# Hybrid GLA / sliding-window trunk on eight cores: undecayed scan state, a projection in four column groups, later row passes of both norms, one mask operation, and three gate tiles held back

**Profile.** The page is one execution under the profiler, slowest core; times in us unless marked ns, Lnnn a source line. Parts: engine busy times, 40 slices in busy tenths (PEclk is TensorE's granted clock), DMA queues, the critical chain, the costliest instruction groups (busy, mean ns, idle before and its releaser), DMA issues.

```text
span 3288.1 us, 48057 instructions; the slowest of 8 cores (3268.2 to 3288.1 us)
## 1 busy us (share of the span) xinstructions
PE 3127.6 (95%) x15968; PEld 1444.2 (44%) x15968; DVE 1434.1 (44%) x2372; ACT 1582.2 (48%) x2836; POOL 996.0 (30%) x654
## 2 busy tenths in 40 slices
PE   7989999999999999999999999999999999999998
PEld 2434444444444444444444434444443444444443
DVE  2541345445254453543535444352434435253515
ACT  2555344545446355464545445454544545454452
POOL 2133212215122151131423326152432525242322
PEclk8779999999999999999999999999999999999999
DMA  9728984778858677686464736446463635546342
GB/s 191 195 78 183 220 279 132 205 183 218 223 158 212 192 196 210 179 219 177 160 222 154 225 115 217 138 157 212 141 219 120 224 116 183 183 152 214 127 162 87
DMA packets 91232, 590.15 MB, mean 179 GB/s; under 512 B 10624, under 2 KB 10896, under 8 KB 31120
## 3 DMA queue, kind: packets, MB, share of 16 engines
q1 hardware_dynamic: 76176, 483.73, 44.4%
q0 software_dynamic: 14816, 103.34, 16.7%
HBM read 582.89 MB, written 93.85 MB: 206 GB/s over the span
## 4 chain that ended last, share of the span: by engine, by line
PE 79%; ACT 8%; issue 5%; DVE 4%; DMA 1%; POOL 1%; ACTq 0%; DVEq 0%; POOLq 0%
PE ps L654 22%; PE ps L637 21%; PE ps L862 7%; PE ps L684 7%; PE ps L758 4%; PE ps L875 3%; PE ps L748 3%; PE ps L768 3%; PE ps L698 2%; ACT tmpa L1222 1%; ACT h L1271 1%; ACT xT L1258 1%; ACT ar L1411 1%; DMA ring<-ws 1%; PE ps L917 1%
## 5 line engine op out<-in xcount | busy, mean ns | idle before, releaser
L637 PE MATMUL ps<-xT,ring 128*128 128x512 bf16 x4096 | 960.1, 382 | 2.2 <-ACT xT L1258 2.2
L654 PE MATMUL ps<-ring,ar 128*128 128x512 bf16 x4096 | 949.3, 380 | 0.0
L637 PEld LDWEIGHTS ps<-xT,ring 128*128 128x128 bf16 x4096 | 398.0, 99 | 471.5 <-issue 30.6
L654 PEld LDWEIGHTS ps<-ring,ar 128*128 128x128 bf16 x4096 | 386.0, 98 | 458.0 <-issue 35.2
L1222 ACT ACTIVATE tmpa<-ps 128x512 f32<-128x512 f32 x512 | 301.9, 592 | 401.8 <-PE ps L637 401.2
L1505 POOL TENSOR_TENSOR h<-h,lnr_sb 128x1024 f32<-128x1024 f32 x128 | 316.3, 2471 | 437.5 <-ACT h L1271 350.6
L1508 POOL TENSOR_TENSOR h<-h,lnr_sb 128x1024 f32<-128x1024 f32 x128 | 313.2, 2447 | 18.6 <-POOL h L1505 0.4
L1531 POOL TENSOR_TENSOR ar<-ar,mask 128x512 bf16<-128x512 bf16 x128 | 147.7, 1154 | 549.0 <-ACT ar L1411 549.0
L684 PE MATMUL ps<-ring,xT 128*128 128x512 bf16 x1024 | 248.8, 387 | 36.4 <-ACT xT L1258 36.4
L1226 ACT ACTIVATE ar<-tmpa 128x512 bf16<-128x512 f32 x384 | 241.8, 630 | 36.2 <-ACT tmpa L1222 1.1
L862 PE MATMUL ps<-ring,xT 128*128 128x512 bf16 x1024 | 246.1, 387 | 9.7 <-DVE xT L1201 7.3
(11 more groups left out here) (132 smaller groups left out, 3430.6 us busy)
## 6 DMA issues: line engine op xcount, KB each, us to landing
ring<-wsb SPq DMA_DIRECT2D x354, 1024.0 KB, 6.9
lnr_sb<-lnr POOLq DMA_DIRECT2D x32, 1024.0 KB, 7.6
ring<-ws POOLq DMA_DIRECT2D x26, 1024.0 KB, 21.2
wsb<-ring SPq DMA_DIRECT2D x26, 1024.0 KB, 12.6
wsb<-ws POOLq DMA_DIRECT2D x23, 1024.0 KB, 13.1
h<-x SPq DMA_DIRECT2D x32, 512.0 KB, 20.5
hmid<-h SPq DMA_DIRECT2D x32, 512.0 KB, 8.3
h<-hmid SPq DMA_DIRECT2D x32, 512.0 KB, 12.8
```

The source lines that it names most:

```text
L637: ins = pe.matmul(ps[b][:], lhsT=wt[:, ((m % 4) * 8 + kc) * 128:((m % 4) * 8 + kc + 1) * 128], rhs=xT[c][:, kc, :], start=(kc == 0), stop= ...
L654: ins = pe.matmul(ps[b][:], lhsT=blk(c, kk)[:, tile_of(t)], rhs=wt[:, half_of(kc)], start=(kk == 0), stop=(kk == 31))
```

**Old kernel.**

| what | before |
|---|---|
| median of 3 runs | 3278.89 us (3278.76 to 3282.51) |
| profiled execution | 3289.71 us, its span on the slowest core 3288.1 us |
| granted TensorE clock, mean of each core | 0.979 to 0.990 |
| TensorE matmuls (PE) busy | 3127.6 us, 95% of the span |
| VectorE (DVE), ScalarE (ACT), GpSimd (POOL) busy | 1434.1, 1582.2, 996.0 us (44%, 48%, 30%) |
| one row pass on ScalarE (L1271); the two on GpSimd (L1505, L1508) | mean 1231 ns; 2471 and 2447 ns |
| one scaling of keys (L1351, 128x128), 128 of them | mean 390 ns |
| one copy of the state (L1384, 128x1024), 32 of them | mean 1040 ns |
| a mask on VectorE (L1187) and on GpSimd (L1531), 128x512, 128 of each | mean 423 and 1154 ns |

**Reference program.**

```python
# SEQ 4096, D_MODEL 1024, DEPTH 2, BATCH 8; bf16 matmul operands are allowed by the kernel
def gla_mixer(...):        # layer 0: 4 heads, key dim 128, value dim 256
    log_a = log_sigmoid(gk_low @ w_gk_up + b_gk) / 16          # gk_low = x @ (1024 x 16)
    # per chunk, bcum = cumsum(log_a), b_last = bcum at the chunk's end
    o_inter   = (q * exp(bcum)) @ state
    attn      = causal(q_i . k_j * exp(bcum_i - bcum_j))
    o         = o_inter + attn @ v
    new_state = exp(b_last) * state + (k * exp(b_last - bcum))^T @ v
    o = rms_norm(o) * norm_g * silu(r);  return o @ w_out

def swa_mixer(...):        # layer 1: 16 query heads, 4 key/value heads of 64, window 128
    pr  = exp(masked scores - m)                               # band of 2 x 128 keys per 128 queries
    out = pr / (sum(pr) + exp(sink - m)) @ v;  return out @ w_out + b_out

def reference(...):
    for i in range(2):
        h = layer_norm(alpha * h + mixer_i(h), ln1_g[i], ln1_b[i])
        h = layer_norm(alpha * h + relu(h @ w_up[i])**2 @ w_down[i], ln2_g[i], ln2_b[i])
        gate = sigmoid(h @ ple_w_gate[i] + ple_b_gate[i])
        h = h + gate * (p[i] @ ple_w_proj[i])
    return h
```

**Patch.**

- The running state is kept without the decay of the last chunk: the update multiplies by the chunk-before's decay, and the decay of the own chunk is applied while the state is copied to bf16 (`sb`, now four ScalarE operations of 128x256). The step `kt` goes; `kh` transposes the keys themselves.
- The projection to the 16 low-rank columns (`gkl`, 8 matmuls) is padded to 32 columns, and its 8 partial products go to four groups of 32 columns (two each); the four partial sums are added by the next matmul (`da`), whose contraction runs over 128 rows.
- The row passes `res` of the second norm come after the four transposes; those of the first norm come one by one between the output projections.
- Both halves of the score masks are done by VectorE in one operation over 128x1024; GpSimd has none.
- Some gaps of the weave change. The last seven gate steps of the last but one job (3 gate matmul groups and 4 projections) are taken out of the last MLP and put between the last norm and its transposes.

```diff
@@ input preparation
+    wgl = np.zeros((128, 8, 32), np.float32)
+    wgl[:, :, 0:16] = w_in[:, 3072:3088].reshape(8, 128, 16).transpose(1, 0, 2)
...
+    wgu = np.zeros((4, 32, 512), np.float32)
+    wgu[:, 0:16, :] = f(inp["gla_w_gk_up"][0])
...
@@ def post_steps(j):
-    for q in range(4):
-        out.append((("tr", j, 2, q), 0.5 if q else 4.0))
-        out.append((("res", j, 2, q), 0))
+    out += [(("tr", j, 2, q), 0.6 if q else 4.0) for q in range(4)]
+    out += [(("res", j, 2, 0), 0.4), (("res", j, 2, 1), 0.6), (("res", j, 2, 2), 1.5)]
     hand = layer_of(j) == 0
     for i in range(2 * NT):
-        out.append((("gt", j, i // 2, i % 2), 0.8 if i else 2.0))
+        out.append((("gt", j, i // 2, i % 2), 0.8 if i else 0.6))
+        if i == 1:
+            out.append((("res", j, 2, 3), 0))
@@ def tail_steps(j, last_half):
-    out += [(("res", j, 1, 0), 0), (("nrm", j, 1, 3), 0), (("res", j, 1, 1), 0)]
+    out.append((("nrm", j, 1, 3), 0))
     out += [(("tr", j, 1, q), 0.5 if q else 3.0) for q in range(4)]
-    out += [(("res", j, 1, 2), 0), (("res", j, 1, 3), 0)]
+    out.append((("res", j, 1, 3), 0))
@@ def wo_steps(j, t):
-        out.insert(1, (("nrm", j, 1, t - 1), 0))
+        out[1:1] = [(("nrm", j, 1, t - 1), 0), (("res", j, 1, t - 1), 0)]
@@ def scan0_steps(j):
-    out = [(("kt", j, 0), 0), (("ab", j, 0), 0.8), (("kh", j, 0), 0.8), (("kt", j, 1), 0), (("ab", j, 1), 0.6), (("kh", j, 1), 0.8)]
+    out = [(("kh", j, 0), 0.8), (("ab", j, 0), 0.8), (("kh", j, 1), 0.6), (("ab", j, 1), 0.8)]
...
-            out += [(("kt", j, t + 2), 0), (("ab", j, t + 2), 1.0), (("kh", j, t + 2), 0.4)]
+            out += [(("ab", j, t + 2), 1.0), (("kh", j, t + 2), 0.4)]
@@ def pre1_steps(j):
-    out += [(("q1", j, cc), 1.0) for cc in range(8)]
-    out += [(("k1", j, m), 1.0) for m in range(2)]
-    out += [(("v1", j, t), 0.8) for t in range(NT)]
+    out += [(("q1", j, cc), 0.9) for cc in range(8)]
+    out += [(("k1", j, m), 0.9) for m in range(2)]
+    out += [(("v1", j, t), 0.7) for t in range(NT)]
...
-            out.append((("sc", j, u, 0), 1.0))
+            out.append((("sc", j, u, 0), 1.2))
...
-                out.append((("nrm", j, 1, t - 1), 0))
+                out += [(("nrm", j, 1, t - 1), 0), (("res", j, 1, t - 1), 0)]
...
-            out.append((("sc", j, u, 1), 1.0))
+            out.append((("sc", j, u, 1), 1.1))
@@ def whole_order():
             side = side[1:]
+            side, held = side[:-8], side[-8:]
...
-    return out + [s for s, _ in post_steps(NJ - 1)]
+    last = [s for s, _ in post_steps(NJ - 1)]
+    at = last.index(("tr", NJ - 1, 2, 0))
+    return out + last[:at] + [s for s, _ in held] + last[at:]
@@ TensorE
                         for kc in range(8):
-                            ins = pe.matmul(ps[b][0:16, :], lhsT=wgl[:, kc, :], rhs=xin(c, kc), start=(kc == 0), stop=(kc == 7))
+                            g = kc % 4
+                            ins = pe.matmul(ps[b][g * 32:(g + 1) * 32, :], lhsT=wgl[:, kc, :], rhs=xin(c, kc), start=(kc < 4), stop=(kc > 3))
...
-                        pe.matmul(ps[b][:], lhsT=wub[0:16, hd * 128:(hd + 1) * 128], rhs=blk(c, A_S)[0:16, :], start=True, stop=True).then_inc(S["pe_da"], 1)
+                        pe.matmul(ps[b][:], lhsT=wub[:, hd * 128:(hd + 1) * 128], rhs=blk(c, A_S), start=True, stop=True).then_inc(S["pe_da"], 1)
...
-                        if due("act_kt", N("kt", j, t)):
-                            pe.wait_ge(S["act_kt"], N("kt", j, t))
+                        if due("dve_k", N("k", j, 3)):
+                            pe.wait_ge(S["dve_k"], N("k", j, 3))
                         for hd in range(4):
-                            ins = pe.transpose(psb[b][:, tile_of(hd)], blk(c, A_KHT + t % 2)[:, tile_of(hd)], identb[:])
+                            ins = pe.transpose(psb[b][:, tile_of(hd)], blk(c, A_K + hd)[:, tile_of(t)], identb[:])
@@ VectorE
                         for hd in range(4):
-                            ins = dve.scalar_tensor_tensor(out=S_f[:, hd, :], in0=S_f[:, hd, :], scalar=ebl[chain(j)][:, hd, t:t + 1], in1=ps[b0 + hd // 2][:, (hd % 2) * 256:(hd % 2) * 256 + 256], op0=ALU.mult, op1=ALU.add)
+                            if t:
+                                fade = ebl[chain(j)][:, hd, t - 1:t]
+                            else:
+                                fade = ebl[chain(j - 1)][:, hd, NT - 1:NT] if j else 1.0
+                            ins = dve.scalar_tensor_tensor(out=S_f[:, hd, :], in0=S_f[:, hd, :], scalar=fade, in1=ps[b0 + hd // 2][:, (hd % 2) * 256:(hd % 2) * 256 + 256], op0=ALU.mult, op1=ALU.add)
...
-                        pb = p_blk(chain(j), u, kt, 0)
+                        pb = blk(chain(j), A_P + (u % 4) * 4 + kt * 2, 2).rearrange("p (a i) -> p a i", a=8)
...
-                        dve.tensor_tensor(out=heads(pb), in0=heads(pb), in1=mask2[:, kt:kt + 1, :].broadcast_to([128, 4, 128]), op=ALU.mult).then_inc(S["dve_sc"], 1)
+                        dve.tensor_tensor(out=pb, in0=pb, in1=mask2[:, kt:kt + 1, :].broadcast_to([128, 8, 128]), op=ALU.mult).then_inc(S["dve_sc"], 1)
@@ ScalarE
-                    elif kind == "kt":
...
-                        for hd in range(4):
-                            ins = act.activation(out=blk(c, A_KHT + t % 2)[:, tile_of(hd)], in_=blk(c, A_K + hd)[:, tile_of(t)], func=AF.Copy, scale=ebl[c][:, hd, t:t + 1])
-                        ins.then_inc(S["act_kt"], 1)
...
-                        act.copy(out=S_b, in_=S_f).then_inc(S["act_sb"], 1)
+                        for hd in range(4):
+                            ins = act.activation(out=S_b[:, hd, :], in_=S_f[:, hd, :], func=AF.Copy, scale=ebl[chain(j)][:, hd, t:t + 1])
+                        ins.then_inc(S["act_sb"], 1)
@@ GpSimd
-                    elif kind == "sc":
...
-                        pool.tensor_tensor(out=heads(pb), in0=heads(pb), in1=mask2[:, kt:kt + 1, :].broadcast_to([128, 4, 128]), op=ALU.mult).then_inc(S["pool_sc"], 1)
```

More of the change, by code:

```diff
@@ L80, in prep_shared @@
     bor = rows(inp["swa_b_out"][0])
-    wgl = np.ascontiguousarray(w_in[:, 3072:3088].reshape(8, 128, 16).transpose(1, 0, 2)).reshape(128, 128)
-    wgu = np.ascontiguousarray(f(inp["gla_w_gk_up"][0]))
+    wgl = np.zeros((128, 8, 32), np.float32)
+    wgl[:, :, 0:16] = w_in[:, 3072:3088].reshape(8, 128, 16).transpose(1, 0, 2)
+    wgl = wgl.reshape(128, 256)
+    wgu = np.zeros((4, 32, 512), np.float32)
+    wgu[:, 0:16, :] = f(inp["gla_w_gk_up"][0])
+    wgu = wgu.reshape(128, 512)
     bqkv = f(inp["swa_b_qkv"][0])
@@ L390 @@
             "wo", "q1", "v1", "sc", "vd", "vc", "car"]
-ACT_SEMS = ["ini", "relu", "up", "lnv", "rst", "nrm", "tr", "res", "gt", "hc", "hp", "da1", "da", "dx", "db", "v", "ra", "kt", "kh", "ssq", "lns", "c1", "sb", "ot", "k1", "sc", "vl", "vb"]
-POOL_SEMS = ["ini", "rm", "res", "dc", "rb", "bo", "sc", "kv"]
+ACT_SEMS = ["ini", "relu", "up", "lnv", "rst", "nrm", "tr", "res", "gt", "hc", "hp", "da1", "da", "dx", "db", "v", "ra", "kh", "ssq", "lns", "c1", "sb", "ot", "k1", "sc", "vl", "vb"]
+POOL_SEMS = ["ini", "rm", "res", "dc", "rb", "bo", "kv"]
 def build_nc():
@@ L470, in build_nc @@
     bor_d = nc.dram_tensor("bor", [128, D], F32, kind="ExternalInput").ap()
-    wgl_d = nc.dram_tensor("wgl", [128, 128], F32, kind="ExternalInput").ap()
-    wgu_d = nc.dram_tensor("wgu", [16, 512], F32, kind="ExternalInput").ap()
+    wgl_d = nc.dram_tensor("wgl", [128, 256], F32, kind="ExternalInput").ap()
+    wgu_d = nc.dram_tensor("wgu", [128, 512], F32, kind="ExternalInput").ap()
     sm_d = nc.dram_tensor("small", [128, SM_W + 256], F32, kind="ExternalInput").ap()
@@ L502, in build_nc @@
         small = sb("small_sb", [128, SM_W], F32)
-        wgl = sb("wgl_sb", [128, 8, 16], BF16)
-        wub = sb("wub", [16, 512], BF16)
+        wgl = sb("wgl_sb", [128, 8, 32], BF16)
+        wub = sb("wub", [128, 512], BF16)
         bgb = sb("bgb", [128, D], BF16)
@@ L531, in build_nc @@
             S[n] = st.enter_context(nc.semaphore(n))
-        A_Q, A_K, A_V, A_G, A_X, A_KH, A_KHT, A_A, A_OG, A_S, A_P = 0, 4, 8, 16, 24, 24, 26, 28, 30, 16, 8
+        A_Q, A_K, A_V, A_G, A_X, A_KH, A_A, A_OG, A_S, A_P = 0, 4, 8, 16, 24, 24, 28, 30, 16, 8
         def blk(c, i, n=1):
@@ L927, in _ @@
                             pe.wait_ge(S["dve_sc"], N("sc", j, u, 1))
-                        if due("pool_sc", N("sc", j, u, 1)):
-                            pe.wait_ge(S["pool_sc"], N("sc", j, u, 1))
                         for b in (b0, b0 + 1):
@@ L1053, in _ @@
                             dve.wait_ge(S["pe_gkl"], N(*step))
-                        dve.tensor_copy(out=blk(chain(j), A_S)[0:16, :], in_=ps[bank_of(step)][0:16, :]).then_inc(S["dve_gkl"], 1)
+                        dve.tensor_copy(out=blk(chain(j), A_S), in_=ps[bank_of(step)][:]).then_inc(S["dve_gkl"], 1)
                     elif kind == "db":
@@ L1181, in _ @@
                         _, j, u, kt = step
-                        pb = p_blk(chain(j), u, kt, 0)
```

(16 more changed lines are left out.)

**Outcome.** Change in run time: -0.8%.

The changed kernel is 0.8% faster than the kernel before: ratio 0.992, 95% interval 0.9896 to 0.9944. It took 3251.42 and 3254.18 us, against 3278.82 us before (median of 4 runs). Three further executions, with a granted clock of 0.825 to 0.93 on the cores of one or both dies, took 3573.88 to 3748.25 us; they bring the recorded median to 3659.57 us and are left out of the ratio and of all that follows. The prediction was 3212 us, with a range of 3190 to 3240 us: about 26 us were gained where 67 were expected.

The account below looks back on a forecast made before the run. The prediction took TensorE to bound the kernel, busy 3127.6 of 3288.1 us. Its terms of removed idle time summed to 78 us, less 11, so 67 us less: 3212 us, 8 times in 10 within 3190 to 3240 us.

Parts of the forecast that it names:

- the case that the kernel came out at 3290 us: Row passes and wide mask delay emptying MLP tiles on VectorE and ScalarE; 1 us waits at some 90 steps; slower: 0.03.
- The keys' scaling: Transposes no longer wait on ScalarE's scaling, 37.5 us in 18 places; 30 us counted, as ScalarE still empties them.
- The gates' wait for the transposed rows: Row passes moved behind the last transposed rows on ScalarE; of 36.4 us of gate waits 32.3 open, 24 us counted.
- The masks and scores: Masks leave GpSimd, which holds TensorE 8.0 us; scores, waiting 14.1 us for banks, stand further apart: 10 us together.
- The projection to the low-rank columns: 64 matmuls costing 17.0 us, in four groups at 0.08 to 0.15 us each: 7 to 12 us less, 9 counted.
- The end: TensorE idles 5.5 and 4.1 us around the last transposes; held gates fill most of the first: 5 us.
- The discount: 11 us off the sum of 78 us, as TensorE waiting less in one place meets ScalarE and VectorE earlier next.

**Why the prediction was wrong.**

**The main cause.** The kernel gained 26 us instead of 67 because of one part of the change. It moves the row passes of layer 1's first norm (they bring the residual rows up to date: one ScalarE operation of 1234 ns, then two of GpSimd) between the output projections, into the middle of the attention. Three of the four thereby run earlier than they did, not later, as the title has it. There ScalarE's pass delays the exponentials, and the GpSimd pass that it releases holds the VectorE mask. With these row passes alone back at their old places the changed kernel took 3190.09 us instead of 3251 to 3254 us, ratio to the kernel before 0.9708 (0.9639 to 0.9776) instead of 0.992 (0.9896 to 0.9944). Of these 61 us, 52 lie in the eight layer-1 jobs and are this cause. Some 6 us lie ahead of job 3 and are not: there six of the eight cores of the changed kernel had a granted clock of 0.81 for some 160 us, and the two without that stretch took 722.5 and 726.0 us to job 3, where the kernel with the passes back took 722.4 us. The prediction's sum had no term for the move: it put it at nothing, without a reason. It named the row passes only for the case that the kernel came out at 3290 us, and there as a hindrance to the emptying of MLP tiles, not to exponentials and masks. That is the step that failed.

**How the loss splits.** The stretch of the eight layer-1 jobs (in which the eight layer-1 mixers run, from the start of job 7 to that of job 15) took 1515.0 us before and 1545.8 us after the change. With only GpSimd's passes put back it took 1514.8 us, with ScalarE's put back too 1493.7 us. So 31 us come from GpSimd's passes beside the masks and, once these are gone, 21 us from ScalarE's ahead of the exponentials. In the changed kernel 22 of 128 masks overlap a GpSimd row pass; they take 1826 ns on the mean, the other 106 take 692 ns. Every one of the 22 started while a pass ran and ended 0.55 us after that pass had ended, whether 0.9 or 1.4 us of the pass were left when it started. The Trainium skill, page "SBUF — State Buffer", section "Who interferes with whom", says that a VectorE instruction with two SBUF inputs contends with a GpSimd instruction that reads SBUF, and that the order of issue decides who blocks the other. By that rule the mask (probabilities and mask, both in SBUF) is blocked by a row pass that began before it; the trace agrees, with 1.97 us instead of 0.69 us.

**What the waits did to the clock.** Once per layer-1 job TensorE idled 3.4 to 3.6 us for a mask, and around most of these waits its granted clock fell from 2.4 to 1.2 GHz for 3.4 or 6.8 us; eight matmuls then took 3.59 us instead of 1.90 us. The time at 1.2 GHz in the eight jobs was 10.2 us before and 42.7 us after the change, 11.9 us with GpSimd's passes back (longest wait for a mask 2.3 us), none with all back (at most 1.0 us). Matmuls ran in 36.1 of the 42.7 us, so half of that, 18 us, is what the clock cost. TensorE's idle time in the same jobs was 67.9 us in the changed kernel and 33.4 us with the passes back. The 34.5 us of idle time and the 18 us of clock add up to the 52 us. The prediction took waits one for one as time and had no term for the clock.

**The keys' scaling, counted as 30 us of a wait of 37.5 us: right.** The undecayed state alone in the kernel before brought it from 3278.82 to 3250.85 us, 28 us, ratio 0.9932 (0.9892 to 0.9972).

**The gates' wait for the transposed rows, counted as 24 us: the wait went, but the term did not stand by itself.** The wait went from 36.4 us to 2.0 us. But with the second norm's row passes and their new gaps alone in the kernel before, the time did not change (3279.56 us, ratio 0.9973, 0.994 to 1.0007): the eight layer-1 jobs took 17 us less, and each layer-0 job 3.9 us more. In layer 0 the weave had moved with the new gaps, and an MLP step of eight matmuls that had covered part of a wait for the keys' scaling was gone from there, by the two traces; single waits grew from 1.8 to 2.1 us to 3.2 to 3.5 us, and the time at 1.2 GHz from 0.4 to 7.7 us a job. With the undecayed state, where there is no scaling to wait for, this cannot arise: in the whole change a layer-0 job fell from 208.7 to 201.0 us with no time at 1.2 GHz, where the undecayed state alone gave 205.2 us. What the remaining 4 us of a job owe to the gates, to the projection and to the other gaps, no run tells apart.

**The masks and scores, counted as 10 us gained: wrong, in size and sign.** The two waits, for the masks and for the exponentials that free the scores' banks, went from 22.1 us to 57.0 us. Taking the masks off GpSimd was sound by itself: with the wide mask alone in the kernel before the eight layer-1 jobs took 1511.4 instead of 1515.0 us. But the term was too large even so. With the first norm's row passes back in place the two waits were still 19.5 us, 4.6 for the masks and 14.9 for the exponentials; the scores further apart did not shorten theirs (14.1 us before). In the changed kernel, masks given back in halves to GpSimd made it slower, 3299 us, because they then queue behind the row passes (waits of up to 6.4 us).

**The projection to the low-rank columns, counted as 9 us of 17.0 us: close.** Its 64 matmuls now keep TensorE busy for 5.4 us, 11.6 us less: 0.084 us each instead of 0.27, a factor of 17.0 / 5.4 = 3.1 from four column groups. No run has it alone, so what it is worth in the kernel's time is not shown. The Trainium skill, page "TensorE: Matmul & The Clock Gate", Part 3, section "Measured speedup vs the span model", tells of a speedup of 3.07 for four row tiles and 2.38 for three column tiles.

**The end, counted as 5 us: close.** The stretch from the start of the last job to the end went from 169.3 to 165.6 us. TensorE's waits around the last transposes and gates fell from 9.6 to 5.2 us, and the end now hangs on GpSimd. In the chain that ended last, for the changed kernel from 3215 us on, the second norm's row passes (L1284 on ScalarE, L1509 and L1512 on GpSimd) stand one behind the other:

```profile
3223.03 1.14 ACT h L1284
3224.21 0.10 issue
3224.31 2.36 POOL h L1509
3226.71 0.08 issue
3226.81 2.35 POOL h L1512
3229.16 2.34 POOL h L1509
...
3242.69 2.62 POOL h L1512
```

**The discount.** The prediction took 11 us off the sum of 78 us for waits that come back elsewhere. Without the move of the first norm's row passes in layer 1 the kernel gained 3278.8 - 3190.1 = 88.7 us, more than the sum, while with it the loss of 52 us was several times the discount. A flat discount stood in for the one cost that had to be read. That the kernel came out faster at all, as forecast, is owed to layer 0: 24 us up to the start of job 3 and 31 us in the next four jobs were gained, against a net loss of 31 us in the layer-1 jobs.

**What to carry to other kernels.**

When a change moves an operation to another place in an engine's queue, go through its new neighbours: what stands behind it there (exponentials behind a row pass), and what it releases on another engine and what that runs beside (a GpSimd pass beside a mask). A mask with two SBUF inputs and a GpSimd pass over SBUF want to be kept apart in time, here worth 31 us in eight jobs. Waits do not add up as gains: when the weave moves, look at what had covered the next wait, as a step of eight matmuls had here. Treat a wait of several microseconds on TensorE as dearer than its length, because the granted clock may drop around it: here the clock added 18 us to 34.5 us of idle time.

**What the runs showed of the hardware.**

- A VectorE mask over 128x1024 in bf16 took 692 ns alone and up to 1977 ns when a GpSimd row pass began before it. All 22 masks that started during such a pass ended 0.546 to 0.553 us after the pass had ended, with 0.9 to 1.4 us of it left at their start. A mask that made headway beside the pass would end sooner after a longer overlap, so these were held.
- Around seven of the eight waits of 3.4 to 3.6 us of TensorE on core 2 the granted clock fell to 1.2 GHz, for 3.4 or 6.8 us, beginning up to 1.3 us before the wait ended; with waits of at most 1.0 us in their place there was no such stretch in the layer-1 jobs.
- With waits of 3.2 to 3.5 us instead of 1.8 to 2.1 us for the keys' scaling in the layer-0 jobs the time at 1.2 GHz rose from 0.4 to 7.7 us a job, and this cost more than the waits themselves: idle time rose by 0.6 us a job, the job by 3.9 us.
- Four column groups of 32 made 64 matmuls over 512 columns take 5.4 us instead of 17.0 us.
